# Unit 0 of an eight-core transformer kernel: another order of compression, values' norm, pooling and late loads

**Profile.** The page is one execution under the profiler, slowest core; times in us unless marked ns, Lnnn a source line. Parts: engine busy times, 40 slices in busy tenths (PEclk is TensorE's granted clock), DMA queues, the critical chain, the costliest instruction groups (busy, mean ns, idle before and its releaser), DMA issues.

```text
span 1607.1 us, 32510 instructions; the slowest of 8 cores (1596.5 to 1607.1 us)
## 1 busy us (share of the span) xinstructions
PE 1517.5 (94%) x10696; PEld 775.4 (48%) x10696; DVE 836.4 (52%) x1765; ACT 812.0 (51%) x1674; POOL 388.6 (24%) x888
## 2 busy tenths in 40 slices
PE   5578899999999999999999999999999999999998
PEld 2354455545555445544554545544555444554443
DVE  6656752458514585245764386344861458413612
ACT  3445475444853448644364346653385544854412
POOL 4312120143101431014231242114220143111210
PEclk9889999999999999999999999999999999999999
DMA  9954769899969997889999999979997898997893
GB/s 177 229 84 94 162 109 215 165 173 181 216 141 178 184 164 149 210 161 172 190 201 215 173 196 199 216 159 165 200 195 164 160 165 153 211 180 139 163 205 97
DMA packets 89251, 277.69 MB, mean 173 GB/s; under 512 B 14048, under 2 KB 21344, under 8 KB 89088
## 3 DMA queue, kind: packets, MB, share of 16 engines
q0 software_dynamic: 57264, 185.77, 70.7%
q1 hardware_dynamic: 31536, 89.81, 16.8%
q10 hardware_dynamic: 288, 0.04, 0.0%
HBM read 421.40 MB, written 33.55 MB: 283 GB/s over the span
## 4 chain that ended last, share of the span: by engine, by line
PE 83%; ACT 4%; DVE 4%; issue 4%; DMA 4%; POOL 1%; DVEq 0%; ACTq 0%; SPq 0%; POOLq 0%
PE ps L1194 26%; PE ps L1177 24%; PE ps L1137 7%; PE ps L934 5%; PE ps L914 5%; PE ps L1071 4%; PE ps L1091 3%; PE ps L1069 2%; PE ps L1019 2%; DMA xm<-x 1%; DMA ws<-ffn_w 1%; PE ps L898 1%; DMA wm<-w_feat 1%; PE ps L1073 1%; ACT PT L1371 1%
## 5 line engine op out<-in xcount | busy, mean ns | idle before, releaser
L1177 PE MATMUL ps<-hT,ws 128*128 128x512 bf16 x2048 | 509.1, 381 | 0.0
L1194 PE MATMUL ps<-ws,fT 128*128 128x512 bf16 x1984 | 500.7, 379 | 1.8 <-DMA ws<-ffn_w 1.0
L854 POOL DMA_DIRECT2D ws<-ffn_w x252 | 137.6, 546 | 863.8 <-PE ps L1194 467.3
L1371 ACT ACTIVATE PT<-ps 128x512 bf16<-128x512 f32 (+3 forms) x544 | 259.8, 494 | 89.0 <-PE ps L1091 61.1
L1177 PEld LDWEIGHTS ps<-hT,ws 128*128 128x128 bf16 x2048 | 178.9, 98 | 168.3 <-issue 4.9
L1194 PEld LDWEIGHTS ps<-ws,fT 128*128 128x128 bf16 x1984 | 175.6, 98 | 162.4 <-issue 3.5
L1451 ACT ACTIVATE yb<-ps 128x512 f32<-128x512 f32 x200 | 119.3, 599 | 164.9 <-PE ps L1177 155.4
L1998 DVE TENSOR_TENSOR fT<-yb 128x512 bf16<-128x512 f32 x200 | 136.2, 696 | 102.5 <-ACT yb L1451 101.7
L1091 PE MATMUL ps<-vaug,PT 128*128 128x65 bf16 x1648 | 137.9, 193 | 2.3 <-DVE uT L1872 1.2
L1091 PEld LDWEIGHTS ps<-vaug,PT 128*128 128x128 bf16 x1648 | 104.9, 98 | 58.0 <-issue 3.3
L1071 PE MATMUL ps<-qx,kslc 128*128 128x512 bf16 (+3 forms) x320 | 110.3, 346 | 3.8 <-ACT PT L1371 3.3
(11 more groups left out here) (305 smaller groups left out, 2019.0 us busy)
## 6 DMA issues: line engine op xcount, KB each, us to landing
ws<-ffn_w POOLq DMA_DIRECT2D x252, 512.0 KB, 10.9
xm<-x SPq DMA_DIRECT2D x32, 512.0 KB, 10.6
x_d<-xm SPq DMA_DIRECT2D x32, 512.0 KB, 7.1
xf<-x_d SPq DMA_DIRECT2D x32, 512.0 KB, 23.4
xm<-x_d SPq DMA_DIRECT2D x32, 512.0 KB, 12.2
wm<-w_out POOLq DMA_DIRECT2D x28, 512.0 KB, 14.3
wm<-w_feat POOLq DMA_DIRECT2D x24, 512.0 KB, 11.7
x_d<-xf SPq DMA_DIRECT2D x16, 512.0 KB, 10.8
```

The lines of the kernel that those rows point to most:

```text
L854: dma(out=ffn_slot(v, k), in_=src).then_inc(*ffn_slot_in(v, k).inc("ffn", v, k))
L1177: t = T.matmul(ps[:, 4 + n % 4, :], lhsT=w, rhs=hT2[:, c, :], start=(c == 0), stop=(c == 7))
L1194: t = T.matmul(ps[:, 4 + ti, :], lhsT=fT[:, s8 * 4 + c, ti * 128:(ti + 1) * 128], rhs=slot[:, c * 512:(c + 1) * 512], start=(s8 == 0 and c ...
L1371: A.activation(out=PT[:, N % NPT, 0:ncol], in_=ps[:, n % 2, 0:ncol], func=AF.Exp, scale=SCALE).then_inc(*act_p.inc(N))
```

**Starting point.**

| | before |
| --- | --- |
| median of 3 runs | 1606.79 us |
| profiled execution | 1608.19 us, span of its slowest core 1607.1 us |
| cores' spans | 1596.5 to 1607.1 us |
| TensorE matmuls busy | 1517.5 us, 94% of the span |
| VectorE, ScalarE, GpSimd busy | 52%, 51%, 24% |
| chain that ended last | TensorE 83%, ScalarE, VectorE, DMA and issue 4% each |
| 60 to 80 us | TensorE busy 9.97 of 20 us, granted clock 0.67 |
| 80 to 100 us | TensorE busy 14.32 of 20 us, granted clock 0.76 |
| 200 to 300 us | TensorE busy 99.9 of 100 us, granted clock 1.00 |

**Computes.**

```python
for l in range(2):
    h = rms_norm(x, pre_mix_norm[l])                      # x: 2048 x 1024 per core
    z = h @ w_in[l]
    (c_val, c_gate, p_in, s_u, s_v, q, kc, vc, ks, vs, kw, vw, g) = split(z)
    # conv: 31 taps per channel over a * sigmoid(gate), then layer norm and silu
    hc = depthwise_conv(c_val * sigmoid(c_gate), conv_w[l]) + conv_b[l]
    y_conv = silu(layer_norm(hc))
    # pooling: mean over the last 2, 4, 8 or 16 positions, less the position itself
    y_pool = (window_mean(p_in) - p_in) @ pool_w[l] * pool_scale[l]
    # spatial gating: v is layer-normed ("the values' norm"), mixed within chunks of 128
    y_sgu = gelu(s_u) * (tril(sgu_w[l]) @ layer_norm(gelu(s_v)) + sgu_b[l])
    # attention: blocks of 32 keys, stride 16, are compressed by a two-layer MLP
    k_cmp, v_cmp = gelu(blocks(kc, vc) @ w1) @ w2
    y_nsa = g0 * attend(q, k_cmp, v_cmp) + g1 * attend(q, top 8 blocks) + g2 * attend(q, last 512)
    x = x + rms_norm(concat(y_conv, y_pool, y_sgu, y_nsa) @ w_out[l])
    h = rms_norm(x)
    x = x + rms_norm(relu(h @ ffn_w1[l]) ** 2 @ ffn_w2[l])
```

**Patch.** In unit 0 the compression's first products stand ahead of unit 1's transposes, and unit 1's projections are laid over the rest of the compression. VectorE does the values' norm after the query and key copies, not after the compressed keys. The load of `bc` and unit 1's x are issued after projection A1 in place of A; GpSimd's weight loads from the fourth feature piece on, and the small loads behind them, wait for the same point. A quarter of unit 0's shifted copies goes from SyncE's queue to GpSimd's. The output weights are issued later in GpSimd's order, the first feed-forward weights behind the convolution, and the load of `gpost` behind the product of the compressed attention. The gate product is written one plane after the other, in all units.

```diff
@@ -199,7 +199,7 @@
         rows += [((name + "1", i), cost) for i in range(4)] + [((name, i), cost) for i in range(4)]
     rows += [(("feat", n), 1.75) for n in range(5)] + [(("qk", k), 0.6) for k in range(3)]
     rows += [(("feat", n), 1.75) for n in range(5, 9)]
-    rows += middle(u)
+    rows += middle(u) if u else first_middle()
     turns = {LAST[g][b] + LAG for b in LAST[g] if b != (0, 1)}
     for n in range(ns + LAG):
         rows.append((("s", n), 0.6))
@@ -224,6 +224,14 @@
     return rows
 
 
+def first_middle():
+    rows = [(("hid", 0), 2.3), (None, 0.6), (("cw2", 0), 0.1), (None, 1.5), (("ckT", 0), 0.1), (None, 1.5)]
+    rows += [(("cq", h), 0.3) for h in range(4)] + [(None, 2.8)] + [(("cp", h), 0.15) for h in range(4)] + [(None, 2.5)]
+    rows += [(("conv", 0), 1.9), (None, 1.5), (("conv", 1), 1.9), (("sel", 0), 0.1), (None, 1.5)]
+    rows += [(("pool", 0), 0.3), (("pool", 1), 0.3), (None, 1.5), (("sgu", 0), 1.0), (("sgu", 1), 1.0)]
+    return rows
+
+
 MIX = [mixer_plan(u) for u in range(NU)]
 FFN = Plan([(None, 4.0)] + [(("w1", n), 1.73) for n in range(32)] + [(("w2", n), 0.865) for n in range(64)])
 
@@ -231,7 +239,8 @@
 def joined(p):
 
     q = MIX[1].begin
-    knots = [(0.0, mt(0, "feat", 8, 1)), (q["A1", 0], mt(0, "cw2", 0)), (q["B1", 0], mt(0, "s", 33)), (q["feat", 0], mt(0, "ct", 0)),
+    knots = [(0.0, mt(0, "hid", 0, 1)), (q["A1", 0], mt(0, "ckT", 0) - 1e-6), (q["A1", 1], mt(0, "cq", 3, 1)), (q["A", 0], mt(0, "cp", 3, 1)),
+             (q["A", 3], mt(0, "s", 2)), (q["B1", 0], mt(0, "s", 33)), (q["feat", 0], mt(0, "ct", 0)),
              (q["qk", 0], mt(0, "out", 1)), (q["feat", 5], mt(0, "out", 5)), (q["feat", 6], mt(0, "out", 7, 2)), (q["hid", 0], 0.88), (1.0, 1.88)]
     for (p0, t0), (p1, t1) in zip(knots, knots[1:]):
         if p <= p1:
@@ -581,8 +590,7 @@
         def wait_shifted(q, u, ch):
 
             q.wait_ge(*gcopy[ch].at(u))
-            if u:
-                q.wait_ge(*gcopy_p[ch].at(u))
+            q.wait_ge(*gcopy_p[ch].at(u))
 
         def wait_copy(q, u, ch):
 
@@ -622,17 +630,16 @@
                     g = u % NG
 
                     if u == 0:
-                        yield mt(0, "A", 3, 1)
-                        q.wait_ge(*pe_tok.at(0, "A", 3))
+                        yield mt(0, "A1", 3, 1)
+                        q.wait_ge(*pe_tok.at(0, "A1", 3))
+                        dma(out=bc[:].rearrange("p a c -> p (a c)"), in_=P["chan"][0].partition_broadcast(128)).then_inc(*bc_in.inc(0))
                         for i in range(4):
                             load_x(1, i, "n1")
                     for ch in range(2):
                         yield mt(u, "feat", 2 * ch + 1, 3) if u != 1 else mt(0, "ot", 0, 3 + ch)
-                        if u == 0 and ch == 0:
-                            dma(out=bc[:].rearrange("p a c -> p (a c)"), in_=P["chan"][0].partition_broadcast(128)).then_inc(*bc_in.inc(0))
                         wait_copy(q, u, ch)
                         for s in range(4):
-                            for b in range(2 if u else 4):
+                            for b in range(2 if u else 3):
                                 dma(out=G[32 * s:32 * s + 32, 4 * ch + b, :], in_=gP[32 * b:32 * b + 32, ch, s % 2, s // 2:s // 2 + 270]).then_inc(*gcopy[ch].inc(u))
                     if 0 < u < NU - 1:
                         yield mt(u, "cq", 0)
@@ -640,6 +647,7 @@
                             load_x(u + 1, i, "n1")
                     if u == 0:
                         yield mt(u, "s", 0)
+                        q.wait_ge(*pe_cp.at(0, 3))
                         for w in range(2):
                             dma(out=gpost[:, w, :], in_=P["post"][0, w].partition_broadcast(128)).then_inc(*post_in[w].inc(0))
                     if u == NG - 1:
@@ -728,7 +736,7 @@
             def wm_time(u, k):
 
                 if u == 0:
-                    return mt(0, "feat", 3, 4)
+                    return mt(0, "feat", 5, 4)
                 uu, kk = user(u, k)
                 return mt(uu, *PIECES[kk], 1)
 
@@ -770,6 +778,8 @@
                 for k in range(NWM):
                     load_wm(0, k)
                 for k in range(4, 10):
+                    if k == 7:
+                        q.wait_ge(*pe_tok.at(0, "A1", 3))
                     load_wm(0, k)
                 dma(out=peT[:].rearrange("p l k -> p (l k)"), in_=P["cmp_pe"].rearrange("p l k -> p (l k)")).then_inc(*param_in.inc())
                 dma(out=w2kv[:], in_=P["cmp_w2"]).then_inc(*param_in.inc("all"))
@@ -791,7 +801,7 @@
                 g = u % NG
                 pieces = list(range((10, 9)[u] if u < 2 else 0, NPIECE))
                 todo = [("load", k, wm_time(u, k)) for k in pieces]
-                todo += [("copy", ch, mt(u, "feat", 2 * ch + 1, 3) if u > 1 else mt(0, "ot", 0, 3 + ch)) for ch in range(2) if u]
+                todo += [("copy", ch, mt(u, "feat", 2 * ch + 1, 3) if u != 1 else mt(0, "ot", 0, 3 + ch)) for ch in range(2)]
                 todo += [("pc", h, mt(u, "cq", h, 3)) for h in range(4)]
                 todo += [("v", 0, mt(u, "B", 3, 4))] + [("conv", 0, mt(u, "sgu", 1, 2))]
                 if u < NU - 1:
@@ -807,7 +817,7 @@
                     elif what == "copy":
                         wait_copy(q, u, k)
                         for s in range(4):
-                            for b in range(2, 4):
+                            for b in range(2 if u else 3, 4):
                                 dma(out=G[32 * s:32 * s + 32, 4 * k + b, :], in_=gP[32 * b:32 * b + 32, k, s % 2, s // 2:s // 2 + 270]).then_inc(*gcopy_p[k].inc(u))
                     elif what == "wpk":
                         q.wait_ge(*pe_conv.at(u - 1, 1))
@@ -837,7 +847,7 @@
                     for k in range(32):
                         n = 32 * v + k
                         if n < NWS:
-                            yield mt(0, "cp", 3, 3) if n < 5 else mt(0, "out", 7, 1)
+                            yield mt(0, "conv", 1, 3) if n < 5 else mt(0, "out", 7, 1)
                             if n >= 5:
                                 q.wait_ge(*pe_out.at(0, 7))
                         elif v == NU - 1 and k >= 28:
@@ -1735,8 +1745,8 @@
                     q.wait_ge(*pe_feat.at(u, n))
                     q.wait_ge(*act_feat.at(u, n - 1))
                     q.wait_ge(*dve_cmp.at(u, "hist"))
-                    V.scalar_tensor_tensor(gP[:, ch, :, 15:271].rearrange("p a t -> p t a"), gate_of(u, ch).rearrange("p (t a) -> p t a", a=2), 1.0,
-                                           ps[:, b0 + n, :].rearrange("p (t a) -> p t a", a=2), op0=ALU.add, op1=ALU.mult).then_inc(*dve_feat.inc(u, n))
+                    V.scalar_tensor_tensor(gP[:, ch, :, 15:271], gate_of(u, ch).rearrange("p (t a) -> p a t", a=2), 1.0,
+                                           ps[:, b0 + n, :].rearrange("p (t a) -> p a t", a=2), op0=ALU.add, op1=ALU.mult).then_inc(*dve_feat.inc(u, n))
 
                 for k in (0, 2):
                     yield mt(u, "qk", k, 1)
@@ -1751,7 +1761,8 @@
                         V.tensor_copy(kwin[0:64, g * 512:(g + 1) * 512], psb[64:128, b0 + 3, 0:512]).then_inc(*dve_qk.inc(u, 2))
 
                 if u == 0:
-                    yield mt(0, "feat", 5, 1)
+                    yield mt(0, "qk", 2, 3)
+                    values_norm(0)
                     n1_guess(1)
                 yield mt(u, "feat", 5, 2) if u != 1 else mt(0, "hT2", 3, 2)
                 q.wait_ge(*act_feat.at(u, 4))
@@ -1789,8 +1800,6 @@
                     V.memset(kcmpT[0:64, 32:128], 0.0)
                 V.tensor_copy(kcmpT[0:64, r0:r0 + 32], psb[0:64, 0, r0:r0 + 32]).then_inc(*dve_cmp.inc(u, "kT"))
                 yield mt(u, "ckT", 0, 2)
-                if u == 0:
-                    values_norm(0)
                 pooling(u, 1)
 
                 yield mt(u, "cp", 3, 1)
```

**Outcome.** The edit hardly moved the run time (-0.25%).

The changed kernel takes 1602.76 us (median of 8 runs, 1600.74 to 1607.65) against 1607.34 us for the kernel before in the same session. The ratio of the mean times is 0.9975, 95% interval 0.9966 to 0.9985. The kernel is faster by 4.6 us between the medians and by 4.0 us, or 0.25%, between the means, a little under half of the 8.8 us that were forecast; the time itself lies inside the stated range. Runs in which one die had a lower granted clock (1759.72 us among these 8 of the kernel before) are left out of every ratio, mean and table, and so is one of 1615.06 us, in which two cores had 0.971.

A forecast was written before the change was run, and what follows sets the result against it. It took TensorE to wait on a chain through VectorE ahead of unit 0's convolution. Gains of 4.8 + 2.5 + 1 + 0.7 = 9 us, less a little absorbed by unit 1's waits, gave 1598.0 us, range 1592.5 to 1603.8.

The forecast's parts named there:

- The norm off the path: Values' norm on VectorE, ahead of unit 0's convolution: moved to the pause after query and key copies, 4.8 us off the path.
- The scores of the compressed keys 2.5 us earlier: Compression's first products run while TensorE waits for unit 1's x; scores move from 70.74 to about 68, some 2.5 us.
- 0.7 us in the attention: Two or three of unit 1's projection groups leave the attention's steps for idle time, counted as 0.7 us.
- The gate product, about 1 us ahead of unit 1: Two gate products of 2.49 us each lose their scattered writes, giving back about 1 us ahead of unit 1.
- The bytes moved are the same, only their order changes: Loads of the whole change: same bytes in a new order; no term in the sum.
- The gain should reach the end: Stages after the convolution: TensorE nearly full, so the 9 us reach the end, less a little absorbed by unit 1's waits.
- The way to the other side: Late weights, masks, compression's parameters or GpSimd's shifted copies land late; TensorE stands 10 us or more, about 1611 us; slower 0.05.

**Why the prediction had the sign right and the size wrong.**

**Main cause.** The kernel is 4.6 us faster between the medians and 4.0 between the means (ratio 0.9975) because three waits of TensorE at the start were shortened: the values' norm left the chain to the convolution, the compression's first products and their activation run while unit 1's x is awaited, and unit 1's gate products on VectorE no longer hold unit 0's output projection. With one of them undone at a time, the mean of the eight cores' spans loses 4.8, 4.1 and 3.3 us of the 7.0 us that the whole change gives it. The time shows only about half of the 7.0 us, because it is the slowest core's, and on the late cores TensorE stops inside the convolution for a fetch of its code behind bulk loads. With these loads held until the convolution was done, the kernel took 1600.5 us, 0.9953 of the time before in place of 0.9975, and no core stopped.

**The norm off the path, forecast at 4.8 us: right.** With the values' norm alone put back, the mean core loses 4.8 us, the convolution starts 4.1 us later on the median core, and the wait ahead of it goes from 3.2 to 3.5 us back to 7.8 to 8.5. The convolution of the changed kernel starts at 77.7 us on the median core, where near 76 was forecast.

**The scores of the compressed keys 2.5 us earlier, and 0.7 us in the attention: near in the trace, too small as the price of the order.** The scores start at 68.3 us on the median core, 2.0 us earlier than before; the forecast was about 68. That is in part luck, for it is what was left after x had come late. With the old order and all else changed they start at 72.6 us: the order with all that follows from it is worth 4.1 us on the mean core, against 3.2 forecast for the two terms. The 0.7 us were not measured by themselves.

**The gate product, about 1 us ahead of unit 1: mis-sized and in the wrong place.** Each product fell from 2.49 to 0.69 us. Written scattered again, it leaves the convolution's start where it was (77.5 and 77.7 us), and costs the mean core 3.3 us later, mainly where unit 1's two products of 2.46 us stand around the copy that the output projection waits for (2.07 us of waiting; 1.93 in the kernel before, 0.38 with the fast product).

**"The bytes moved are the same, only their order changes": this step failed.** The new order of the loads was taken as free, and it is not, in two places.
First, the load of bc, the 640 KB of gains and offsets that the norm reads, now goes ahead of unit 1's x on the same queue. On the slowest core the x is asked for 4 us earlier and takes 20.5 us to land, not 14.6. ScalarE's second sum of squares waits for it up to 3.7 us and holds the key, value and query copies. TensorE then stands 2.6 to 5.2 us ahead of unit 0's last projections and takes 6.7 to 8.3 us for 24 matmuls that took 5.34, with the granted clock at 0.50, its lower level of 1.2 GHz, for part of them (52 to 56 us on cores 2 and 6). They end 4.5 us later on the median core. With the sums of squares moved behind the copies, all of this idle time went and none of the loss (convolution at 78.0 us, mean core 1.9 us slower), since unit 1's norms wait for the same x. With bc moved behind x, the x came in time and the norm waited up to 7.95 us for bc. So the early norm and the early x want the same stretch of the same queue.
Second, 5.5 MB of loads now stand close ahead of the convolution's second half, which starts at 80 to 83 us: the residual x and the post-norm gains are issued at 72 to 78 us and not at 60 to 70, and the five feed-forward weight loads at 73 to 78, much as before (72 to 78). The weight loads were meant to stand behind the convolution, but they have only a place in GpSimd's order and no wait, and the convolution has come forward to them. Seven of eight cores stop there for 0.3 to 2.8 us, always after the same 57 matmuls, each until 1.2 to 1.5 us behind the landing of a packet of code. With the same loads issued at 83 to 89 us, and nothing else changed, the slowest core gains 3.0 us (standard error 0.9) and the mean core 0.5.

**"The gain should reach the end": right for the mean core, wrong for the metric.** The mean core is 7.0 us earlier at unit 1's compression and 7.0 us over all runs at the end, so nothing was lost on the way. The latest core is only 4.1 us earlier at unit 1's compression: its loss lies in unit 0. The distance from the mean to the slowest core grew from 3.9 to 7.3 us, and with the loads held it is 4.8. A sum read from the one core whose profile was shown could not see this.

**The way to the other side** was late weights, masks or copies, at 10 us. TensorE waited for none of these in the changed kernel. The price of the reordered loads was paid at the x, at TensorE's code and in the norm's need of bc.

Left open: the three parts undone one by one give 12.2 us, more than the whole gives. The last projections that end 4.5 us later are part of the difference. The stop for code is not peculiar to the new order: the kernel before has 0.40 to 0.74 us of it on three cores, and with the old order of the compression it is 0.26 to 1.98 us on four, each time ahead of the first pooling product. The old order of all loads with everything else changed was not tried, so how the rest divides is not shown. The order and the place of bc were measured on another chip, against the kernel before there.

**What to carry to other kernels.**

When a change moves loads, price it by the queue and not by the bytes: write down for each load what now stands ahead of it, and which engine's in-order work waits for its landing. A later place in an engine's order is not a later time: where a load must not be issued before a stage is done, it needs a wait. Look at all cores, since the time is that of the slowest: a stop that hits cores unequally takes more from the time than from the mean. Where an unrolled stretch of many short matmuls stops at the same instruction on several cores with no semaphore to blame, look at the queue of instructions, and keep bulk loads from being issued just ahead of that stretch.

**What the runs showed of the hardware.**

- TensorE's code comes through the same DMA engines as the data. On the slowest core one 16 KB packet of the instruction queue (1.47 MB in 90 packets) was under way from 84.59 to 85.48 us, with the two data queues taking 99% of the sixteen engines' time between them from 84 to 85, and TensorE restarted at 86.96 after 2.76 us of standing. On the seven cores that stopped, the restart came 1.2 to 1.5 us behind the end of this packet. With 5.5 MB of loads issued later, the packet had landed at least 2.0 us before its code was due, and all eight cores ran through. The Trainium skill, page "Runtime: NRT & Kernel Launch", section "Instruction fetch mechanics", says that an engine fetches its code in 16 KiB blocks over its own DMA queue and that crossing a block boundary costs little, mostly hidden. The trace agrees on the block (1.47 MB / 90 = 16 KB) and on the queue; the cost was not hidden here, up to 2.76 us on one core, 3.46 us with the sums of squares moved and 3.78 us with bc behind x.
- After 2.6 to 5.2 us of standing, the 24 matmuls that follow took 6.7 to 8.3 us in the changed kernel, and 5.34 us on every core where the pause was 0.74 us. The pause alone does not settle it: four cores of two other kernels stood 2.49 to 3.10 us and took 5.34 us (the norm put back, the gate product scattered). On core 2 of the changed kernel the granted clock from 50 to 60 us is 0.66, with 0.50 from 52 to 54, on the same core before 0.82 and 1.00:

```profile
50.00:60.00 10.00, 7.64 (x24) 2.83 (x24) 4.55 (x15) 5.91 (x11) 3.49 (x9) 0.66 0.74 123
52.00:54.00 2.00, 1.64 (x4) 0.58 (x5) 0.00 (x0) 2.00 (x4) 0.00 (x0) 0.50 1.26 213
```

- A product of 128x512 elements from PSUM takes VectorE 2.49 us when its bf16 output alternates between two planes, and 0.69 us when it reads the pairs apart and writes each plane in one run.
